# Mixture-of-experts stage on one core: the block's output product placed in the next block, rounded down weights in two homes, weights packed per partition

## What was changed

1. The output product of a block leaves the end of that block and stands in `weigh(n)`, at the start of the next one; `weigh(0)` multiplies by a zero weight, and `weigh(total)` follows the loop. The weights of the rows move by one column for it. `edown` now starts at 2 and not 1.
2. `wd_hi` and `wd_lo` have two homes, chosen by the expert's parity, so that an expert's are made during the last block of the expert before it; in VectorE's order the subtraction now stands ahead of the previous block's output product.
3. The three matrices of an expert lie in one array, packed by partition on the host: each of the three loads reads 8 KB in one run for each partition, where wg and wu were read in runs of 1 KB and wd in runs of 4 KB.
4. Two fills of 64 rows stand in place of the one of 128 ahead of the loop, so the counter starts at 32.

```diff
@@ -216,7 +216,7 @@
 
 def build(nc, x, c, ctx, c_ctx, ada_w, ada_b, w_in, q_norm_g, w_uq, kv_norm_g, w_ukv, pool_w,
           pool_scale, conv_dw, conv_b, conv_ln_g, conv_ln_b, conv_pw, w_out, ln1_g, ln1_b,
-          router_w, router_bias, exp_wg, exp_wu, exp_wd, sh_wg, sh_wu, sh_wd, ln2_g, ln2_b,
+          router_w, router_bias, exp_w, sh_wg, sh_wu, sh_wd, ln2_g, ln2_b,
           const, zero_rows, out):
     with ExitStack() as stack:
         def sb(name, shape, dt=F32):
@@ -335,7 +335,7 @@
         hmE = cut(OA + 9216, 256, 2)
         silE = cut(OA + 9472, 256, 2)
 
-        wd_hi, wd_lo = (part(OB + 2048 * n, 2048, 2) for n in range(2))
+        wd_hi, wd_lo = ([part(OB + 4608 * p + 2048 * n, 2048, 2) for p in range(2)] for n in range(2))
         hm_hi, hm_lo = (part(OB + 4096 + 256 * n, 256, 2) for n in range(2))
         ln2_rows = cut(OF + 6144, 2 * D, 2)
         chosen = cut(OA + 6144, TOPK * LT * E, TOPK, LT)
@@ -543,8 +543,8 @@
 
             def expert(e, slot, which=(0, 1, 2)):
                 for n in which:
-                    dst, src = ((wg[slot], exp_wg), (wu[slot], exp_wu), (wd[slot], exp_wd))[n]
-                    sp.dma_start(dst, src[e].rearrange("(k p) f -> p k f", p=P)).then_inc(weights_in[slot], 16)
+                    dst, piece = cut(slots[slot] + 2048 * n, 2048), slice(2048 * n, 2048 * (n + 1))
+                    sp.dma_start(dst, exp_w[e][:, piece]).then_inc(weights_in[slot], 16)
 
             sp.wait_ge(proj_done, LT)
             expert(0, 1)
@@ -564,10 +564,10 @@
                 for s in range(4):
 
                     before = sp.value_load(nb_tab[0:1, bass.ds(E + 4 * (g - 1) + s + 1, 1)], min_val=1, max_val=BLOCKS)
-                    sp.wait_ge(edown, before + 1)
+                    sp.wait_ge(edown, before + 2)
                     expert(4 * g + s, (s + 1) % 4)
             total = sp.value_load(nb_tab[0:1, 2 * E:2 * E + 1], min_val=1, max_val=BLOCKS)
-            sp.wait_ge(scattered, total * 16 + 16)
+            sp.wait_ge(scattered, total * 16 + 32)
             for t in range(LT):
                 sp.dma_start(z1[:, t, :], acc_dram[t * P:(t + 1) * P, :]).then_inc(acc_in[t], 16)
             for t in range(LT):
@@ -679,7 +679,7 @@
             def turn_rows(first=False):
                 for k in range(KD):
                     mm = nc.tensor.transpose(bank(2 + k // 4, P, (k % 4) * P), xe[:, k * P:(k + 1) * P], ident)
-                    if first and k == 0:
+                    if first and k < 2:
                         mm.then_inc(edown, 1)
                 mm.then_inc(xT_done, 1)
 
@@ -707,7 +707,7 @@
                         for k in range(2):
                             pe.wait_ge(ehm, (first + j) * 2 + k + 1)
                             for h in range(2):
-                                for term, (a, w) in enumerate(((hm_hi, wd_hi), (hm_hi, wd_lo), (hm_lo, wd_hi))):
+                                for term, (a, w) in enumerate(((hm_hi, wd_hi[s % 2]), (hm_hi, wd_lo[s % 2]), (hm_lo, wd_hi[s % 2]))):
                                     mm = nc.tensor.matmul(bank(4 + h), a[:, k, :], w[:, k, HALVES[h]],
                                                           start=k == 0 and term == 0, stop=k == 1 and term == 2)
                         mm.then_inc(edown, 1)
@@ -756,7 +756,7 @@
                     act.wait_ge(weights_in[slot], g * 48 + 48)
                     act.wait_ge(edown, first + 1)
                     for k in range(2):
-                        nc.scalar.copy(wd_hi[:, k, :], wd[slot][:, k, :]).then_inc(whi_ready, 1)
+                        nc.scalar.copy(wd_hi[s % 2][:, k, :], wd[slot][:, k, :]).then_inc(whi_ready, 1)
                     with act.Fori(0, n) as j:
                         for f in range(2):
                             act.wait_ge(eup_done, (first + j) * 2 + f + 1)
@@ -929,7 +929,8 @@
                     start_sums(1, 0, 2)
             dve.wait_ge(hot_used, TOPK * LT)
             then(ts(ids[:, :], bank(7, NB), -1.0, cst[:, C_SPARE:C_SPARE + 1], ALU.mult, ALU.add))
-            V.tensor_copy(wts[:, 0:NB], bank(7, NB, NB)).then_inc(ids_ready, 1)
+            V.memset(wts[:, 0:1], 0.0)
+            V.tensor_copy(wts[:, 1:NB + 1], bank(7, NB, NB)).then_inc(ids_ready, 1)
             start_sums(1, 2)
 
 
@@ -943,7 +944,18 @@
             dve.wait_ge(xT_done, 1)
             keep_rows()
             dve.wait_ge(acc_out, 16 * LT)
-            V.memset(w_now[:, :], 0.0).then_inc(y_ready, 1)
+
+            def weigh(n):
+
+                V.tensor_copy(w_now[:, :], wts[:, bass.ds(n, 1)]).then_inc(w_ready, 1)
+                dve.wait_ge(edown, n + 2)
+                dve.wait_ge(w_ready, n + 1)
+                dve.wait_ge(scattered, n * 16 + 16)
+                for h in range(2):
+                    ins = stt(ye[:, HALVES[h]], bank(4 + h), w_now[:, 0:1], gates[:, 1, HALVES[h]], ALU.mult, ALU.mult)
+                ins.then_inc(y_ready, 1)
+
+            total = dve.value_load(nb_tab[0:1, 2 * E:2 * E + 1], min_val=1, max_val=BLOCKS)
             with dve.Fori(0, E // 4) as g:
                 for s in range(4):
                     slot = (s + 1) % 4
@@ -951,11 +963,11 @@
                     first = dve.value_load(nb_tab[0:1, bass.ds(E + 4 * g + s, 1)], min_val=0, max_val=BLOCKS - 1)
                     for k in range(2):
                         dve.wait_ge(whi_ready, g * 8 + 2 * s + k + 1)
-                        ins = tt(wd_lo[:, k, :], wd[slot][:, k, :], wd_hi[:, k, :].bitcast(F32), ALU.subtract)
+                        ins = tt(wd_lo[s % 2][:, k, :], wd[slot][:, k, :], wd_hi[s % 2][:, k, :].bitcast(F32), ALU.subtract)
                     ins.then_inc(wlo_ready, 1)
                     with dve.Fori(0, n) as j:
+                        weigh(first + j)
                         dve.wait_ge(y_ready, first + j + 1)
-                        V.tensor_copy(w_now[:, :], wts[:, bass.ds(first + j, 1)]).then_inc(w_ready, 1)
                         for f in range(2):
                             dve.wait_ge(esil, (first + j) * 2 + f + 1)
                             tt(hmE[:, f, :], bank(f, P, P), silE[:, f, :], ALU.mult).then_inc(hm_step, 1)
@@ -965,13 +977,7 @@
                             tt(hm_lo[:, f, :], hmE[:, f, :], hm_hi[:, f, :].bitcast(F32), ALU.subtract).then_inc(ehm, 1)
                         dve.wait_ge(xT_done, first + j + 2)
                         keep_rows()
-                        dve.wait_ge(edown, first + j + 2)
-                        dve.wait_ge(scattered, (first + j) * 16 + 16)
-                        dve.wait_ge(w_ready, first + j + 1)
-                        for h in range(2):
-                            ins = stt(ye[:, HALVES[h]], bank(4 + h), w_now[:, 0:1], gates[:, 1, HALVES[h]], ALU.mult, ALU.mult)
-                        ins.then_inc(y_ready, 1)
-
+            weigh(total)
 
             dve.wait_ge(ln2_in, 32)
             for i in range(LT + 1):
@@ -1026,7 +1032,8 @@
             pool.wait_ge(zn_out[0], 64)
             pool.wait_ge(zn_out[1], 64)
 
-            nc.gpsimd.dma_start(acc_dram[SEQ:SEQ + P, :], zero_rows).then_inc(scattered, 16)
+            for r in range(2):
+                nc.gpsimd.dma_start(acc_dram[SEQ + 64 * r:SEQ + 64 * (r + 1), :], zero_rows[0:64, :]).then_inc(scattered, 16)
             total = pool.value_load(nb_tab[0:1, 2 * E:2 * E + 1], min_val=1, max_val=BLOCKS)
             nc.gpsimd.tensor_copy(id_in[:, :], ids[:, 0:1]).then_inc(id_step, 1)
             pool.wait_ge(id_step, 1)
@@ -1045,7 +1052,7 @@
                 pool.wait_ge(id_step, b * 2 + 3)
                 carry(0)
                 fetch()
-                pool.wait_ge(scattered, b * 16 + 16)
+                pool.wait_ge(scattered, b * 16 + 32)
                 nc.gpsimd.tensor_copy(id_out[:, :], ids[:, bass.ds(b, 1)]).then_inc(id_step, 1)
                 pool.wait_ge(id_step, b * 2 + 4)
                 pool.wait_ge(y_ready, b + 2)
@@ -1973,6 +1980,9 @@
     for name in NAMES:
         a = np.asarray(inputs[name])
         arrays[name] = np.ascontiguousarray(a[0] if name in LAYERED else a)
+    up = [arrays.pop(n).reshape(E, KD, P, FE).transpose(0, 2, 1, 3).reshape(E, P, KD * FE) for n in ("exp_wg", "exp_wu")]
+    down = arrays.pop("exp_wd").reshape(E, 2, P, D).transpose(0, 2, 1, 3).reshape(E, P, 2 * D)
+    arrays["exp_w"] = np.ascontiguousarray(np.concatenate(up + [down], axis=2))
     arrays["const"] = shape_constants()
     arrays["zero_rows"] = np.zeros((P, D), np.float32)
     args = {n: nc.dram_tensor("in_" + n, a.shape, F32, kind="ExternalInput").ap() for n, a in arrays.items()}
```

## What the kernel has to compute

```python
# attention and mixing precede this; t is (1024 tokens, 1024), 32 experts, top 4 of them per token
def _swiglu(t, wg, wu, wd):
    return (jax.nn.silu(t @ wg) * (t @ wu)) @ wd        # wg, wu: 1024 x 256, wd: 256 x 1024

def add_expert(acc, xs):
    g_e, wg_e, wu_e, wd_e = xs
    return acc + g_e[:, None] * _swiglu(t, wg_e, wu_e, wd_e), None

out, _ = lax.scan(add_expert, _swiglu(t, sh_wg, sh_wu, sh_wd), (gates.T, exp_wg, exp_wu, exp_wd))
...
zl = _post_norm(zl, out, mod_l[5], ln2_g[l], ln2_b[l])
```

## Baseline

| | before |
|---|---|
| median of 3 runs | 1518.79 us (1517.92 to 1519.18) |
| profiled execution | 1520.69 us, its span 1518.7 us |
| mean granted TensorE clock | 0.972 |
| PE, DVE, ACT, POOL busy | 1388.8, 873.3, 532.7, 471.3 us |
| DMA over the span | 229.49 MB in 133221 packets, mean 151 GB/s |
| share of the chain that ended last | PE 55%, DMA 22%, of it 20% the scatter to `acc_rows` |

### Its profile

How to read it: one execution, slowest core, us unless ns; L and a number is a source line. 1 busy time by engine, 2 the same in 40 slices (tenths; PEclk the granted TensorE clock), 3 DMA queues, 4 the chain that set the end, 5 groups by cost and what they waited for, 6 DMA issues and landing times.

```text
span 1518.7 us, 22694 instructions
## 1 busy us (share of the span) xinstructions
PE 1388.8 (91%) x7589; PEld 1034.3 (68%) x7590; DVE 873.3 (58%) x1635; ACT 532.7 (35%) x1017; POOL 471.3 (31%) x586
## 2 busy tenths in 40 slices
PE   4999987999999989999999899999999999999950
PEld 1546554766777766444435788898988989989950
DVE  5279786677576783254348455445455454454446
ACT  0300235777777767121120233223233223232212
POOL 1000259323242322234400233333333333333327
PEclk9999997999999999999999999999999999999985
DMA  9844310000000011611243699959799798884453
GB/s 321 297 139 139 111 32 0 1 1 1 0 1 28 3 40 49 222 42 42 78 181 121 230 347 344 277 131 294 201 344 287 214 291 226 250 257 102 97 149 155
DMA packets 133221, 229.49 MB, mean 151 GB/s; under 512 B 6285, under 2 KB 100870, under 8 KB 133126
## 3 DMA queue, kind: packets, MB, share of 16 engines
q1 hardware_dynamic: 117302, 170.67, 32.3%
q0 software_dynamic: 15872, 58.20, 16.3%
HBM read 187.96 MB, written 42.47 MB: 152 GB/s over the span
## 4 chain that ended last, share of the span: by engine, by line
PE 55%; DMA 22%; DVE 10%; ACT 4%; issue 4%; POOL 3%; DVEq 1%; SPq 1%; POOLq 0%; ACTq 0%
DMA acc_rows<-arena,id_out 20%; PE psum L700 9%; PE psum L591 6%; PE psum L711 4%; PE psum L615 4%; PE psum L1189 4%; PE psum L1206 3%; PE psum L1382 2%; PE psum L1342 2%; PE psum L1366 2%; PE psum L1385 2%; PE psum L1367 2%; PE psum L1368 2%; PE psum L1383 2%; DVE arena L972 2%
## 5 line engine op out<-in xcount | busy, mean ns | idle before, releaser
L700 PEld LDWEIGHTS psum<-arena 128*128 128x128 f32 x2560 | 292.2, 193 | 12.6 <-issue 9.1
L700 PE MATMUL psum<-arena 128*128 128x128 f32 x2560 | 295.5, 277 | 4.7 <-issue 3.0
L972 DVE SCALAR_TENSOR_TENSOR arena<-psum,w_now,gates 128x512 f32<-128x512 f32 x108 | 76.1, 746 | 189.3 <-DMA acc_rows<-arena,id_out 169.7
L711 PE MATMUL psum<-parts 128*128 128x512 f32 x648 | 163.5, 401 | 15.3 <-DVE parts L965 15.3
L763 ACT ACTIVATE arena<-psum 128x128 f32<-128x128 f32 x108 | 30.0, 278 | 350.7 <-PE psum L700 350.7
L711 PEld LDWEIGHTS psum<-parts 128*128 128x128 f32 x648 | 118.7, 190 | 42.0 <-DVE parts L965 18.9
L1521 ACT ACTIVATE arena<-psum 128x512 f32<-128x512 f32 x160 | 95.6, 597 | 81.2 <-PE psum L1368 77.5
L1053 POOL DMA_INDIRECT acc_rows<-arena,id_out x54 | 107.4, 1988 | 27.2 <-issue 27.2
L591 PE MATMUL psum<-arena 128*128 128x512 f32 x256 | 112.8, 600 | 1.5 <-DVE arena L1787 1.5
L1946 POOL TENSOR_TENSOR prob_parts<-arena,prob_parts 128x512 fp32r<-128x512 f32 x43 | 60.6, 1410 | 158.9 <-ACT prob_parts L1523 158.9
L743 ACT ACTIVATE arena<-psum,mod 128x128 f32<-128x128 f32 x220 | 82.9, 457 | 59.7 <-PE psum L681 59.7
(11 more groups left out here) (287 smaller groups left out, 2391.7 us busy)
## 6 DMA issues: line engine op xcount, KB each, us to landing
arena<-in_exp_wg SPq DMA_DIRECT2D x24, 1024.0 KB, 9.0
arena<-in_exp_wu SPq DMA_DIRECT2D x24, 1024.0 KB, 12.5
arena<-in_exp_wd SPq DMA_DIRECT2D x24, 1024.0 KB, 15.5
arena<-in_ada_w SPq DMA_DIRECT2D x19, 1024.0 KB, 5.2
arena_b<-in_exp_wg SPq DMA_DIRECT2D x8, 1024.0 KB, 9.1
arena_b<-in_exp_wu SPq DMA_DIRECT2D x8, 1024.0 KB, 13.0
arena_b<-in_exp_wd SPq DMA_DIRECT2D x8, 1024.0 KB, 16.2
arena_b<-in_ada_w SPq DMA_DIRECT2D x5, 1024.0 KB, 12.4
```

What stands on the lines that cost most here:

```text
L700: mm = nc.tensor.matmul(bank(f, P, m * P), w[:, k, f * P:(f + 1) * P], xeT[:, k, :], start=k == 0, stop=k == KD - 1)
L711: mm = nc.tensor.matmul(bank(4 + h), a[:, k, :], w[:, k, HALVES[h]], start=k == 0 and term == 0, stop=k == 1 and term == 2)
L972: ins = stt(ye[:, HALVES[h]], bank(4 + h), w_now[:, 0:1], gates[:, 1, HALVES[h]], ALU.mult, ALU.mult)
```

## A guess before measuring

TensorE was taken as nearly always busy in the expert stage, with little more than its 15.3 us idle time to win; 1519 - 4 (order) - 4 (packed weights) gives 1511 us, final block's product 0, range 1501 to 1537.

## Measured

Change in run time: -0.8%.

The changed kernel took 1508.03 us (median of 19 runs, 1502.72 to 1513.97) beside 1519.18 us of the kernel before on the same chips: a ratio of 0.992, 95% interval 0.9906 to 0.9934, 11 to 12 us faster. The profiled execution has a span of 1503.5 us against 1518.7, at a clock of 0.974 against 0.972; these two executions lie 15 us apart, more than the medians. Almost all of the difference lies in the expert stage: the first scatter issues at 866.7 us before and 866.0 after, the last at 1467.0 and 1451.5.

What follows compares the result with a forecast made beforehand.

Steps and rivals of the forecast that it cites:

- the scatter's turn: Expert stage: about 1.5 us of output product, 0.8 to the issue, 10.3 to landing, some 12.6 us against TensorE's 11.
- strongest way to a slower kernel: Longer weight runs hold the 16 engines, 2 us more per contended landing, turn 14.6 us, kernel about 1545 us; slower had 0.32.
- The packed weights: Expert weight loads: 1 KB runs become 8 KB runs; little speed expected, as slices already move 344 GB/s; 4 us.
- half a microsecond on a scatter: Expert stage: the estimated time packed weights take off a contended scatter, given as another 4 us of the kernel.
- The order of VectorE's work: Expert stage: low-half subtractions move ahead of the output product, taking 2.4 us out between landing and split; 4 us of 15.3.
- the slack: Start of one-block expert runs: the won time is largely spent, as the first product starts at about 1212.4 instead of 1210.
- the order does not matter: Where turns stay longer than TensorE's blocks for many blocks, the order of VectorE's work was said not to matter.

## Review

### Why the prediction was right in its direction and short in both of its parts

**The outcome and its cause.** The kernel became 11 to 12 us faster, 1508.03 against 1519.18 us (ratio 0.992), where 8 us were forecast, and two causes of like size add up. Packed weights alone gave 0.9962 of the time before (1511.48 us); VectorE's new order alone, with the two homes it needs and the weights read as before, gave 0.996 (1512.65 us); together they give 0.992. Both act on one thing: in stretches of one-block experts the 16 DMA engines are full, so scatters land late, VectorE is held, and TensorE waited 15.3 us ahead of the down matmuls. With only an eighth of the weights' bytes (the rest never read), and the old order, that wait was gone and the kernel took 1492.01 us. How large each half is, is less sure than that there are two: with the old order and the weights in runs of 4 KB and not 8, the kernel reached 0.9927.

**The bound.** The prediction said that TensorE bounds the stage, that what can be won is about the 15.3 us, and that the scatter's turn (12.6 us against TensorE's 11) is what holds VectorE. The profiles bear out the turn: with the scatters landing in 6.0 to 7.6 us, in the run with an eighth of the bytes, VectorE never waited for one, and the 15.3 us were 0. The ceiling was too low: full DMA engines cost the kernel before some 27 us, as the same run shows, since the other parts of a block were longer too and not only the one wait. In the profiled execution of before some 3.8 us were TensorE's clock at its lower level: once at the stage's start, where the up matmuls of a block took 9.38 us and not 7.41, and once after a wait of 2.09 us, where the down matmuls took 4.47 us and not 3.04. That the time stayed under the forecast's ceiling, and above the lower end of its range, is thus in part luck. The prediction's strongest way to a slower kernel, 1545 us, also lay outside the upper end of its own range, 1537 us.

**The packed weights (4 us forecast).** This term was forecast at about half of its size: alone they brought 7.4 us. How half a microsecond on a scatter becomes 4 us was not worked out, and the step behind it, that slices at 344 GB/s stood near the limit, so that a contended scatter would land only half a microsecond sooner, was wrong. The limit was not of the bytes alone but of the pieces too: a 1 KB run held an engine for 50 ns, an 8 KB run for 328 ns, so each KB cost 50 and then 41 ns. An expert's loads fill the engines for 7.9 and not 9.2 us. With the packed weights alone the full stretch from 895 to 950 us moved 358 and not 344 GB/s, and its scatters landed in 8.9 and not 10.2 us (medians), 1.3 us sooner; with the whole change it moved 375 GB/s, and slices of 1.4 us in it up to 453 GB/s. The Trainium skill (SBUF — State Buffer, A bandwidth-pool intuition that's wrong) gives about 358 GB/s for the way between HBM and a core, as half of what a stack gives to two cores; one core ran here, and its mixed traffic of loads, gathers and scatters was counted above that. That the time for each KB is the whole of the packing's gain is not shown: 4 KB runs cost 42 ns for each KB, a little more than 8 KB runs, and yet the kernel was at 0.9927 with them and at 0.9962 with 8 KB runs.

**The order of VectorE's work (4 us forecast).** Alone it brought 6.3 us, again more. The prediction called the slack, that is, the time between a scatter's landing and the moment by which VectorE's split has to be ready, largely spent, as the subtractions put off the output product at an expert's first block until 2.4 us after the down matmuls (its terms, 1208.9 + 1.0 + 2.4, add up to 1212.3 and not to 1212.4). That start is about as late as forecast: for a block whose down matmuls end at 918.2 us, the subtractions end at 920.4 and the product starts at 921.1. But there the product waited another 0.6 us for the landing of the previous scatter, beyond the subtractions, so the later start cost nothing, and the split was never late again: with the new order the down matmuls waited 0 us, with either way of reading weights. What was missing in the reasoning is the next wait in line. With the weights read as before, 13.1 us came as waits of the transposes for gathered rows, where it had been 1.0 us: on the same full DMA engines a gather took 9.4 to 10.4 us to land. Only together with packed weights, where it took 5.8 to 8.1 us, does that wait shrink, to 4.9 us. That in a stretch in which the scatter's turn is longer than TensorE's block the order does not matter was right: with the order alone TensorE was busy for 50.7 us of the stretch from 895 to 950 us, against 49.9 us before and 53.5 with both.

**What the prediction left out.** Moving the subtraction also shortened the scatter's issue on GpSimd, from 2.17 to 1.67 us, as it no longer ran beside it. Putting the issue 0.43 us later, in the kernel with the new order and the old weights, took its ratio from 0.996 to 0.9978, with intervals that overlap, and its expert stage in the profile from 602.9 to 607.1 us. So how the new order's half divides between slack and issue is not settled. The two homes by themselves are not what gained: with homes and packed weights kept and the product put back into its own block the kernel took 0.9951, which the packed weights alone explain (0.9962; the intervals overlap).

**The other side.** The prediction's way to a slower kernel was that long runs hold the engines against the scatter's rows, with 2 us more on each contended landing. It did not come about: in the full stretch the scatters landed 1.3 us sooner, and over the stage a gather or scatter piece held its engine for 276 ns before and 277 ns after. A trace of it is there: with 8 KB runs and the old order the first scatter that met a whole load took up to 12.6 us instead of 11.8, and with wg and wu read in 4 KB runs instead the kernel before reached 0.9927, where 8 KB runs gave 0.9962.

### What to carry to other kernels

Where two transfers share full DMA engines, count the engines' time (pieces times the time of one) and not the bytes: making a transfer that nobody waits for cheaper lets the one that somebody waits for land sooner. When an order of work takes away a wait, look for what the waiting engine will meet next; if the same resource is behind it, a good part of the gain is lost there until that resource is relieved as well. Runs of 4 KB were enough here.

### What the runs showed of the hardware that was not expected

- The time of one DMA piece was 50 ns for 1 KB, 169 ns for 4 KB and 328 ns for 8 KB: by the first two, about 11 ns for a piece and 39.7 ns for each KB.
- In the kernel before, the issue of an indirect scatter on GpSimd took 2.16 to 2.65 us in 30 of 54 blocks, each time beside VectorE's subtraction of two SBUF tiles of 1024 columns, and 1.61 or 1.62 us in the others, of which one met a part of such a subtraction; in the changed kernel, where none of these ran beside it, all took 1.61 to 1.73 us. Where the weights' traffic was nearly gone the median was 2.20 us as well, so it is not the DMA traffic. That agrees with the Trainium skill (SBUF — State Buffer, Who interferes with whom): a VectorE instruction with two inputs in SBUF contends with a GpSimd instruction that reads SBUF.
- Two more one-element operations on GpSimd (0.19 us each) ahead of a DMA's issue delayed it by only 0.06 us; five more delayed it by 0.43 us.
